# A fused identity and column table on the sync engine's queue, and a later distance step, in a hybrid attention layer on eight cores

### Which function is being tuned?

```python
def hybrid_layer(x, w_in, b_gate, g_q_a, w_uq, g_kv_a, w_ukv, w_o_mla, w_o_dil,
                 w_out, ln1_g, ln1_b, w_ff1, w_ff2, ln2_g, ln2_b):
    B, S, D = x.shape
    proj = x @ w_in
    q_a, kv_a, k_r, qkv_d, gates = jnp.split(proj, SPLITS, axis=-1)
    y_a = mla_attention(q_a, kv_a, k_r, g_q_a, w_uq, g_kv_a, w_ukv) @ w_o_mla
    qkv_d = qkv_d.reshape(B, S, 3, DIL_HEADS, DIL_HEAD_DIM)
    o_b = dilated_attention(qkv_d[:, :, 0], qkv_d[:, :, 1], qkv_d[:, :, 2])
    y_b = o_b.reshape(B, S, DIL_WIDTH) @ w_o_dil
    g = jax.nn.sigmoid(gates.reshape(B, S, N_BRANCH, D) + b_gate)
    mixed = (g[:, :, 0] * y_a + g[:, :, 1] * y_b) @ w_out
    h = layer_norm(ALPHA * x + mixed, ln1_g, ln1_b)
    f = jnp.square(jax.nn.relu(h @ w_ff1)) @ w_ff2
    return layer_norm(ALPHA * h + f, ln2_g, ln2_b)
```

### What was edited?

The identity (128 columns) and the per-channel columns (39) become one input and one SBUF tile, `tables`, of 167 columns. Its load is issued by SyncE right behind the second load of `w_kv`, which in SyncE's order follows the first three loads of x_t with w_dv; ScalarE's queue keeps the positions alone. All that waited for `ident_in` or `cols_in` waits for `tables_in`. `spread` moves from behind `kv.1` to behind `kv.4` in the order of VectorE's work, and TensorE waits for the masks made from the bank rather than for the distances before it writes the bank again.

The description of the large loads is also rewritten: each kind of weight lies in DRAM as one flat array of blocks, `GROUPS` says how many units one load brings, and SyncE waits once where two slots were freed by the same unit. `w_ff2` has 32 units. Before, units 30 and 31 had a load each; by `GROUPS["ff2"]` they are brought by one.

```diff
@@ -85,7 +85,7 @@
     o.6 pv.7 pv_out.7 o.7 z_end.3 z_t.3
 """.split()]
 BEGIN = [(word.split(".")[0], int(word.split(".")[1])) for word in """
-    dv.0 kv.0 dv.1 kv.1 spread.0 dv.2 kv.2 dv.3 kv.3 dv.4 kv.4 dv.5 kv.5 dv.6 kv.6 dv.7 dv_end.0 kv.7 kv_end.0
+    dv.0 kv.0 dv.1 kv.1 dv.2 kv.2 dv.3 kv.3 dv.4 kv.4 spread.0 dv.5 kv.5 dv.6 kv.6 dv.7 dv_end.0 kv.7 kv_end.0
     qa.0 qa.1 kv_norm.0 qa.2 qa.3 qa_end.0 dk.0 dk.1 kv_t.0 qa_sum.0 dk.2 dk.3 qa_t.0 dk.4 dk.5
     uq.0 uq.1 uq.2 uq_end.0 dk.6 dk.7 dk_end.0 dq.0 dq.1 dq.2 dq.3 dq_end.0
 """.split()]
@@ -108,28 +108,33 @@
 NRING = 7
 LAG = 1
 AHEAD = NRING - LAG
-NRAW, NLATE, NSINGLE = 24, 20, 2
+NRAW, NLATE = 24, 20
+
+WIDTH = {"xdv": S + DW, "kv": KVR, "qa": 2 * QL, "dk": DW, "uq": 2 * QL, "dq": 2 * DW, "ukv": NKVL * DW, "z": FB, "o": FB, "out": FB, "ff1": FB, "ff2": FB}
+GROUPS = {"xdv": [1] * 8, "kv": [2] * 4, "qa": [1] * 4, "dk": [2] * 4, "uq": [1] * 3, "dq": [1] * 4, "ukv": [1] * 2,
+          "z": [2] * 8, "o": [2] * 4, "out": [2] * 4, "ff1": [2] * 16, "ff2": [2] * 31 + [1] * 2}
+LOAD_AT, UNITS_IN, BLOCK_AT = {}, {}, {}
+for _kind, _sizes in GROUPS.items():
+    _first = 0
+    for _g, _size in enumerate(_sizes):
+        UNITS_IN[_kind, _g], BLOCK_AT[_kind, _g] = _size, P * _first * WIDTH[_kind]
+        for _n in range(_size):
+            LOAD_AT[_kind, _first + _n] = (_kind, _g), _n * WIDTH[_kind]
+        _first += _size
 LOADS, SPLITS = [], []
-PAIRED = ("z", "o", "out", "ff1", "ff2")
 
 
 def load_at(unit):
 
     kind, n = unit
-    if kind == "ff2" and n >= KF - NSINGLE:
-        return ("last", n - (KF - NSINGLE)), 0
-    return ((kind, n // 2), n % 2 * FB) if kind in PAIRED else (unit, 0)
+    return LOAD_AT["xdv" if kind == "dv" else kind, n]
 
 
 for _u in UNITS:
+    if load_at(_u)[0] not in LOADS:
+        LOADS.append(load_at(_u)[0])
     if _u[0] == "dv":
-        LOADS.append(("xdv", _u[1]))
         SPLITS.append(("x", _u[1]))
-    elif _u[0] in ("kv", "dk"):
-        if _u[1] % 2 == 0:
-            LOADS.append((_u[0], _u[1] // 2))
-    elif load_at(_u)[0] not in LOADS:
-        LOADS.append(load_at(_u)[0])
     SPLITS += [i for i in ITEMS if i[:2] == _u]
 LN = {u: n for n, u in enumerate(LOADS)}
 SN = {u: n for n, u in enumerate(SPLITS)}
...
@@ -187,10 +189,10 @@
         DONE_AT[load_of(SPLITS[_n])[0]] = _at, SPLITS[_n]
     elif _kind == "unit" and load_at(UNITS[_n])[0] in LN and UNITS[_n][0] not in ("kv", "dk", "ukv"):
         DONE_AT[load_at(UNITS[_n])[0]] = _at, UNITS[_n]
-SIZE = [2 if u[0] in PAIRED else 1 for u in LOADS]
+SIZE = [-(-UNITS_IN[u] * WIDTH[u[0]] // FB) for u in LOADS]
 SLOT, BEFORE = [], []
 for _n, _u in enumerate(LOADS):
-    _s = min(range(0, NRAW + NLATE, SIZE[_n]), key=lambda s: (max(FREE_AT[s:s + SIZE[_n]]), s))
+    _s = min(range(0, NRAW + NLATE, (1, 2, 4, 4)[SIZE[_n] - 1]), key=lambda s: (max(FREE_AT[s:s + SIZE[_n]]), s))
     _all = range(_s, _s + SIZE[_n])
     SLOT.append(_s)
     BEFORE.append([FREED_BY[s] for s in _all])
...
@@ -254,12 +256,12 @@
         zraw = sb("projection_halves", [P, 2, FB])
         zt = sb("gates_t", [P, 2, KD * OWN])
         mb = sb("mixed_b", [P, KD * OWN])
-        ident = sb("ident", [P, P])
+        tables = sb("tables", [P, P + COLS_W])
+        ident, cols = tables[:, 0:P], tables[:, P:]
         fold = sb("fold", [P, OWN])
         average = sb("average", [P, P])
         difference = sb("difference", [P, P])
         alpha_i = sb("alpha_ident", [P, P])
-        cols = sb("columns", [P, COLS_W])
         eps = sb("eps", [P, 2])
 
         xt = sb("x_t", [P, KD, 2, S], F32R, early)
...
@@ -349,11 +351,8 @@
 
         def load(u):
 
-            kind, n = u
-            if kind == "last":
-                return a["w_ff2"][(KF - NSINGLE + n) // 2][:, n % 2 * FB:(n % 2 + 1) * FB]
-            packed = {"xdv": "xdv", "z": "w_gate"}
-            return a[packed.get(kind, "w_" + kind)][n]
+            w = UNITS_IN[u] * WIDTH[u[0]]
+            return a["w_" + u[0]][BLOCK_AT[u]:BLOCK_AT[u] + P * w].rearrange("(p n) -> p n", p=P)
 
         def own_tile(buf, tile):
 
...
@@ -389,7 +388,9 @@
         @block.sync
         def _(sp):
             for n, u in enumerate(LOADS):
-                for freed_by, slot in zip(BEFORE[n], range(SLOT[n], SLOT[n] + SIZE[n])):
+                for m, (freed_by, slot) in enumerate(zip(BEFORE[n], range(SLOT[n], SLOT[n] + SIZE[n]))):
+                    if freed_by is not None and freed_by in BEFORE[n][:m]:
+                        continue
                     if freed_by in SN:
                         sp.wait_ge(w_low, SN[freed_by] + 1)
                         if freed_by[0] == "dv":
@@ -411,7 +412,9 @@
                     first = S
                     sp.dma_start(raw_place(u)[:, 0:S], src[:, 0:S]).then_inc(x0_in, 16)
                 sp.dma_start(raw_place(u)[:, first:src.shape[1]], src[:, first:]).then_inc(raw_in[SLOT[n]], 16)
-                if u == ("xdv", KD - 1):
+                if u == ("kv", 1):
+                    sp.dma_start(tables[:, :], a["tables"]).then_inc(tables_in, 16)
+                if u == ("xdv", len(GROUPS["xdv"]) - 1):
                     sp.dma_start(cst[:, :], a["const"]).then_inc(cst_in, 16)
             for c in range(2):
                 cs = slice(c * S // 2, (c + 1) * S // 2)
...
@@ -468,8 +472,6 @@
             copy = ACT.Copy
 
             act.dma_start(zraw[0:1, 0, 0:S + P], a["pos"]).then_inc(pos_in, 16)
-            act.dma_start(cols[:, :], a["cols"]).then_inc(cols_in, 16)
-            act.dma_start(ident[:, :], a["ident"]).then_inc(ident_in, 16)
 
             def prep(split):
 
...
@@ -702,7 +704,7 @@
             def spread():
 
                 dve.wait_ge(pos_ps, 1)
-                dve.wait_ge(cols_in, 16)
+                dve.wait_ge(tables_in, 16)
                 nc.vector.tensor_scalar(distance[:, :], bank[0][:, 0:DKEYS], cols[:, COL_POS:COL_POS + 1], None, ALU.subtract).then_inc(dist_set, 1)
 
                 last = slice(3 * ROPE, 3 * ROPE + 1)
...
@@ -933,7 +935,7 @@
             def q_a(i):
                 if i == 0:
                     pe.wait_ge(xo_set, KD)
-                    pe.wait_ge(dist_set, 1)
+                    pe.wait_ge(mask_set, 2)
                 return own_pair(i, ("qa", i), QL)
 
             def dq(i):
...
@@ -1228,9 +1230,18 @@
                     gain()
 
 
+def blocks(kind, units):
+
+    w, n = [], 0
+    for size in GROUPS[kind]:
+        w.append(units[n:n + size].transpose(1, 0, 2).ravel())
+        n += size
+    return np.concatenate(w)
+
+
 def by_parts(w, parts):
 
-    return np.ascontiguousarray(w.reshape(-1, parts, P, w.shape[1]).transpose(0, 2, 1, 3).reshape(-1, P, parts * w.shape[1]))
+    return w.reshape(-1, parts, P, w.shape[1]).transpose(0, 2, 1, 3).reshape(-1, P, parts * w.shape[1])
 
 
 def kernel(**inputs):
...
-    shared["w_ff2"] = by_parts(np.asarray(inputs["w_ff2"])[0], 2)
+    w["ff2"] = by_parts(np.asarray(inputs["w_ff2"])[0], 1)
-    shared["ident"] = np.eye(P, dtype=np.float32)
-                   cols=np.ascontiguousarray(np.concatenate(columns + [np.tile(order[:OWN], 2)[None, :], np.full((1, P), order[:P].max())]).T.astype(np.float32)))
+                   tables=np.concatenate([np.eye(P)] + [c.T for c in columns + [np.tile(order[:OWN], 2)[None, :], np.full((1, P), order[:P].max())]], axis=1).astype(np.float32))
```

More of the change, by code:

```diff
@@ L141, in load_of @@
     kind, n = split[:2]
[L142 to L149, removed]
+    load, first = LOAD_AT["xdv" if kind in ("x", "dv") else kind, n]
+    w = {"x": S, "dv": DW, "kv": KVR, "dk": DW, "ukv": DW}[kind]
+    first += {"x": 0, "dv": S, "kv": 0, "dk": 0, "ukv": split[-1] * DW}[kind]
+    last_unit = LOAD_AT.get((load[0], n + 1), (None, 0))[0] != load
+    return load, slice(first, first + w), last_unit and kind != "x" and (kind != "ukv" or split[2] == NKVL - 1)
 def place_of(tile):
@@ L326, in layer_kernel @@
         raw_in = [sem(f"raw_in{n}") for n in range(NRAW + NLATE)]
-        x0_in, ident_in, cst_in, cols_in, pos_in, ln_in = (sem(n) for n in ("x0_in", "ident_in", "cst_in", "cols_in", "pos_in", "ln_in"))
+        x0_in, cst_in, tables_in, pos_in, ln_in = (sem(n) for n in ("x0_in", "cst_in", "tables_in", "pos_in", "ln_in"))
         pos_ps, dist_set, mask_set, tab_set, gain_ps, gain_set = (
@@ L367, in raw_place @@
         def raw_place(u):
-            slot, width = SLOT[LN[u]], SIZE[LN[u]] * FB
+            slot, width = SLOT[LN[u]], UNITS_IN[u] * WIDTH[u[0]]
             for places, buf in ((range(NRAW), raw), (AFTER_X, late_x), (AFTER_RING, late_r), (AFTER_VALUES, late_v), (AFTER_LAST, late_k)):
@@ L426, in own_copy @@
                 pool.wait_ge(w_high, SN[("x", k)] + 1)
-                nc.gpsimd.tensor_copy(xo[:, k, :], raw_place(("xdv", k))[:, 0:OWN]).then_inc(xo_set, 1)
+                u, columns, _ = load_of(("x", k))
+                nc.gpsimd.tensor_copy(xo[:, k, :], raw_place(u)[:, columns.start:columns.start + OWN]).then_inc(xo_set, 1)
```

(29 more changed lines are left out.)

### Where does the old version spend its time?

How to read it: one execution, slowest core, us unless ns; L and a number is a source line. 1 busy time by engine, 2 the same in 40 slices (tenths; PEclk the granted TensorE clock), 3 DMA queues, 4 the chain that set the end, 5 groups by cost and what they waited for, 6 DMA issues and landing times.

```text
span 211.8 us, 2705 instructions; the slowest of 8 cores (207.5 to 211.8 us)
## 1 busy us (share of the span) xinstructions
PE 189.9 (90%) x1065; PEld 107.7 (51%) x1065; DVE 59.9 (28%) x133; ACT 61.2 (29%) x131; POOL 17.5 (8%) x28
## 2 busy tenths in 40 slices
PE   3199999999999999999999788799999999997670
PEld 0188988899977568243445352433333353332120
DVE  0368733458533023525224231420000000000013
ACT  3257433485500138433533540201111111000000
POOL 0162010000550041300000000000000000000000
PEclk9999999999999999999999999769999999999888
DMA  5899999999999999999999999999999999999401
GB/s 100 244 315 321 339 319 326 327 327 309 348 344 340 334 347 328 344 337 331 340 309 313 317 337 344 339 342 336 344 331 340 344 337 344 331 337 306 159 2 50
DMA packets 12149, 64.50 MB, mean 305 GB/s; under 512 B 1509, under 2 KB 1895, under 8 KB 6122
## 3 DMA queue, kind: packets, MB, share of 16 engines
q1 hardware_dynamic: 11680, 64.12, 91.6%
q10 hardware_dynamic: 458, 0.23, 0.4%
HBM read 64.08 MB, written 0.26 MB: 304 GB/s over the span
## 4 chain that ended last, share of the span: by engine, by line
PE 68%; DMA 20%; ACT 5%; DVE 3%; issue 2%; DVEq 0%; SPq 0%; ACTq 0%
PE bank L922 31%; PE bank L890 26%; DMA raw_loads<-in_w_ff 16%; DMA raw_loads<-in_xdv 3%; PE bank L1108 2%; PE bank L1098 2%; PE bank L1122 1%; ACT kv_then_probabilities L567 1%; DVE bn_statistics L810 1%; PE bank L1165 1%; PE bank L1090 1%; ACT L567 1%; PE bank L1191 1%; PE bank L1144 1%; ACT gates_t L592 1%
## 5 line engine op out<-in xcount | busy, mean ns | idle before, releaser
L890 PE MATMUL bank<-weight_parts,x_t 128*128 128x288 f32 (+1 forms) x168 | 32.2, 356 | 4.8 <-DVE weight_parts L684 4.8
L890 PEld LDWEIGHTS bank<-weight_parts,x_t 128*128 128x128 f32 x168 | 28.4, 202 | 10.0 <-DVE weight_parts L684 6.4
L922 PE MATMUL bank<-raw_loads,hidden_t 128*64 128x512 f32 x80 | 20.3, 637 | 3.3 <-DMA raw_loads<-in_w_ff 3.3
L684 DVE TENSOR_TENSOR weight_parts<-raw_loads,weight_parts 128x512 fp32r<-128x512 f32 (+1 forms) x28 | 17.9, 663 | 15.4 <-ACT weight_parts L484 15.4
L922 PE MATMUL bank<-raw_loads,x_own 128*64 128x512 f32 (+2 forms) x128 | 22.2, 480 | 0.0
L810 DVE BATCH_NORM_STATS2 bn_statistics<-bank 128x6 f32<-128x512 f32 x2 | 1.4, 698 | 73.0 <-PE bank L922 73.0
L484 ACT ACTIVATE weight_parts<-raw_loads 128x512 fp32r<-128x512 f32 (+1 forms) x28 | 15.6, 572 | 18.1 <-PE bank L890 10.0
L890 PE MATMUL bank<-x_t,weight_parts 128*128 128x384 f32 x96 | 17.8, 340 | 0.0
L890 PEld LDWEIGHTS bank<-x_t,weight_parts 128*128 128x128 f32 x96 | 16.5, 188 | 0.9 <-issue 0.9
L922 PE MATMUL bank<-raw_loads,h_t 128*64 128x512 f32 x64 | 14.3, 594 | 0.0
L922 PEld LDWEIGHTS bank<-raw_loads,hidden_t 128*64 128x64 f32 x80 | 5.9, 141 | 15.4 <-issue 11.3
(11 more groups left out here) (172 smaller groups left out, 209.5 us busy)
## 6 DMA issues: line engine op xcount, KB each, us to landing
raw_loads<-in_w_ff SPq DMA_DIRECT2D x18, 1024.0 KB, 33.3
raw_loads<-in_w_gate SPq DMA_DIRECT2D x8, 1024.0 KB, 22.3
late_raw_loads_of_ring<-in_w_ff SPq DMA_DIRECT2D x7, 1024.0 KB, 32.1
raw_loads<-in_xdv SPq DMA_DIRECT2D x7, 512.0 KB, 11.9
raw_loads<-in_w_out SPq DMA_DIRECT2D x3, 1024.0 KB, 24.8
raw_loads<-in_w_dk SPq DMA_DIRECT2D x4, 512.0 KB, 16.3
raw_loads<-in_w_dq SPq DMA_DIRECT2D x4, 512.0 KB, 18.4
raw_loads<-in_w_o SPq DMA_DIRECT2D x2, 1024.0 KB, 18.9
```

The costliest lines, as they stand in the source:

```text
L684: nc.vector.tensor_tensor(dst, src, high.bitcast(F32), ALU.subtract).then_inc(signal, 1)
L890: ins = nc.tensor.matmul(out_, stationary(s), moving(m), start=first and n == 0, stop=last and n == 2)
L922: ins = nc.tensor.matmul(acc[c * OWN:(c + 1) * OWN, 0:w], stationary, raw_place(brought)[:, at:at + w], start=first, stop=last)
```

### What were the times without the change?

| what | before |
|---|---|
| time, median of 3 runs | 212.91 us (211.71 to 212.98) |
| profiled execution, its own time | 213.8 us |
| span of its slowest core (core 2) | 211.8 us |
| spans of the eight cores | 207.5 to 211.8 us |
| TensorE matmul busy | 189.9 us (90%) |
| VectorE, ScalarE, GpSimd busy | 59.9, 61.2, 17.5 us |
| DMA moved | 64.50 MB, mean 305 GB/s |
| chain that ended last | PE 68%, DMA 20%, ACT 5%, DVE 3%, issue 2% |
| DMA rate, 10 to 14 us | 320 GB/s |

### What did the forecast say?

The prediction took the kernel to be bound by its loads. A 0.7 us gain at the start, with nothing for the distances or the tail's wait, gave 212.91 - 0.7 = 212.2 us, range 210.6 to 213.7 us.

### What happened to the run time?

The edit cost 0.56% of the run time.

| what | before | after |
|---|---|---|
| time, median of 22 runs each | 212.85 us | 213.99 us |
| ratio | | 1.0056, 95% interval 1.0036 to 1.0077 |
| profiled execution, its own time | 213.8 us | 214.51 us |
| spans of the eight cores | 207.5 to 211.8 us, mean 209.6 | 209.3 to 212.7 us, mean 210.9 |
| chain that ended last | PE 68%, DMA 20% | PE 55%, DMA 29% |

The change made the kernel slower by 0.56%, about 1.2 us. The sign was not the one forecast, and the time lies above the range.

A forecast was written before the change was run, and what follows sets the result against it.

The forecast's parts named there:

- the one forecast: Whole kernel: a little faster, 212.91 - 0.7 = 212.2 us.
- On the slowest core the waiting units hide this.: Tail of w_ff2: TensorE's wait of about 1 us for the last pair would not show on the slowest core.
- the right mechanism: Tail: the last two w_ff2 units share one load, so the first waits for both; about 1 us more, 213.9 us.
- A gain of 0.7 us at the start: Start, small loads: gain put at 0.7 us, between 0.2 us of packet time and at most 2.1 us.
- The slow stretch: Start, while small loads are under way: DMA at 98 GB/s from 4 to 6 us and 213 from 6 to 8.
- one that any first load meets: Start: most of the DMA slowness was taken to come with any first load, as identity and columns are only 83.5 KB.
- the 0.2 us of packet time: Start, ScalarE's queue: least gain; 290 packets take 0.36 us, the fused table's 128 still need 0.16 us.
- The kernel is bound by its loads: Whole kernel: loads set the time; the chain's last load, of MLP weights, lasts 34.79 us and ends at 199.50 us.
- Moving the distances: VectorE's and TensorE's order near the start: moving the distances costs and gives nothing at the end.
- a gain of the DMA engines at the start would come through to the end: Start to end: loads queue for tens of microseconds, so DMA gains should reach the end; TensorE or VectorE gains should not.
- the likeliest of the three cases: Whole kernel: time within 1% of before, chance 0.74; faster by over 1% had 0.17, slower by over 1% 0.09.
- the side that was thought unlikely: Whole kernel: slower than before; the tail was called the strongest way there, and slower by over 1% had 0.09.

### Why was the prediction wrong?

**The cause.** The main cause of the loss is the last load. The new description brings the last two of 32 units of w_ff2 in one load, where they had one each. Its list of loads for w_ff2, `[2] * 31 + [1] * 2`, has room for 64 units, so the two single entries at its end are never reached. TensorE then can't start the first of them until both have landed. With the old kernel's two single loads and nothing but a wait for both of them, the time rose by a ratio of 1.0060 (1.0041 to 1.0079). With the old kernel and the paired load alone it rose by 1.0071 (1.0045 to 1.0097). With the changed kernel and single loads again it was 1.0005 (0.9985 to 1.0025). The change as a whole measured 1.0056 (1.0036 to 1.0077). So the paired load at the tail is the whole of the loss that can be measured, and the wait alone is enough to make it.

**The size.** Count from the start of unit 28. Before the change, TensorE began unit 30 at 1.76 us and unit 31 half of 1.89 us later, at 2.71 us. The last single load was there at 2.51 us (core 7; 2.49 to 2.55 us on seven cores), so unit 31's data came 0.2 us before they were wanted. With the pair, TensorE begins both units only at 2.44 us, when all the data are there. From the start of unit 28 to the statistics that is 4.43 us for 3.70 us on core 7, 0.7 us more. With the wait for both single loads TensorE began them at 2.62 us, and 2.62 - 1.76 gives 0.9 us. In the timed executions the mean span of a core rose by 1.0 us with the wait and by 1.0 us with the pair in the old kernel, and the span of the slowest core by 1.2 and 1.4 us. So the slowest of eight cores lost a little more than the mean, and the time, which measures the slowest, rose by 1.2 to 1.5 us. The lower ends of these losses are 0.8 to 1.0 us; what is left over the 0.7 to 0.9 us of one core, a few tenths, no run assigns.

**"On the slowest core the waiting units hide this."** This step of the prediction failed. The prediction had named the right mechanism, that the first of the two units waits for both, and priced it about right, 1 us for a time of 213.9 us. Then it set the term to nothing because of one core, and closed its range at 213.7 us, below its own price. Its reading of that core was right: on core 2 of the profile before, TensorE ran units 28 and 29 at half its clock (granted 0.50) after a wait of 1.92 us, in 3.43 us. The last load landed meanwhile, and a pair would have cost nothing there:

```profile
199.54 3.43 PE L922 MATMUL bank<-raw_loads,hidden_t 128*64 128x512 f32 x8 [1.92 <-DMA raw_loads<-in_w_ff]
202.75 2.14 PE L922 MATMUL bank<-late_raw_loads_of_values,hidden_t 128*64 128x512 f32 x8
```

The other seven cores ran the same two units in 1.94 us at full clock and had nothing to hide a wait behind. The core with the longest span in one execution was the exception. After the change all eight cores waited. With the step judged on the other seven and no gain at the start, the sum would have been 212.85 + 0.7 to 0.9, or 213.6 to 213.8 us, and slower the likeliest sign.

**A gain of 0.7 us at the start.** This second term failed too: it was 0 as far as can be measured. The identity and the columns left ScalarE's queue, and it sent 2 packets instead of 290 in 30 us. Yet the eight cores moved 205 GB/s over the first 12 us before and after, and with single loads at the tail the changed kernel measured 1.0005, where 0.7 us would be 0.997. The slow stretch stayed: 148 GB/s from 4 to 6 us before, 122 after. What causes it no run shows, but it is there without the small loads. The prediction did suspect this ("one that any first load meets") and still took a third of it. Even the 0.2 us of packet time is too small to be seen. The Trainium skill, "DMA: Bandwidth & Descriptors", section "Issuing engines are not separate DMA queues", says that loads started by different engines run on the same 16 DMA engines. By that, moving 83.5 KB from one issuing engine to another takes no traffic away, and the traces agree with 205 GB/s over the first 12 us on both sides.

**What came out as said.** The kernel is bound by its loads: the DMA share of the first 190 us is 0.98 or 0.99 on every core on both sides. Moving the distances cost nothing at the end that can be seen: it stayed in the kernel that measured 1.0005, though together with the fused table and the new slots, whose shares no run takes apart. Whether a gain of the DMA engines at the start would come through to the end was not tested, as there was no gain. The time also stayed within 1% of before, the likeliest of the three cases, but on the side that was thought unlikely.

### What carries over to other kernels?

In a kernel bound by its loads, the work that is left when the last byte lands is paid in full. Here the ratio was 1.0005 with one unit in the last load, 1.0056 with two and 1.0178 with four. So the last load should feed as little work as it can: one unit per load at the end costs one more issue and is worth about 1.2 us here. When a loop over loads is rewritten as a table, compare its last entries with the old ones, and price a wait at the tail on every core of the trace and not on the slowest alone.

### What was unexpected of the hardware?

- The end of the stream is one late DMA engine. With the paired last load, the last two loads of 1 MB were waited out 2.43 to 2.47 us apart on every core, while 1 MB at the 335 GB/s of the long stretch before takes 3.1 us. Meanwhile the DMA share was 0.11 and then 0.04 (core 7, 200 to 204 us), so about one of the 16 engines was still at work. The packet records of core 7 show it: the sixteen parts of the last load were there between 195.75 and 203.77 us, and from 201.5 us on there was one packet of 8 KB at a time, 309 ns each. Eight of them, a sixteenth of 1 MB, take 2.5 us, which is the time between the two loads. That is 26.5 GB/s, where a sixteenth of 335 is 21. The last engine is no faster packet for packet: from 100 to 185 us the median packet of 8 KB took 309 ns as well, but one in ten took over 600 ns, so that the mean was 390. Why one engine lags, and why the long packets are gone at the end, no run shows. The Trainium skill, "DMA: Bandwidth & Descriptors", section "Why a DMA increments its semaphore by 16 and not by 1", says that the engines of one DMA finish independently and that only the full count means that all has landed. The trace agrees: TensorE was released at 203.81 us, behind the last of that trickle at 203.77 us.
- An idle TensorE can cost twice. With four units in the last load, core 0 waited 3.86 us and then ran at the lower of its two clocks (granted 0.50, 1.2 GHz), so that 3.65 us of work took 6.11 us. The four cores that were hit had waited 3.06 to 3.86 us, the four that kept the full clock 2.91 to 2.94 us. The wait alone does not decide it: core 2 of the kernel before fell to 0.50 after one of 1.92 us. This is most likely why the ratio came to 1.0178 instead of the 1.014 that two more units at full clock would give.
